# Query tiles of an expert-retrieval stage moved into row places, with their products one behind each group

### What does this kernel compute?

```python
def peer_ffn(x, wq, sub_keys, u_tab, v_tab):
    ...
    def block(xi):                       # 128 tokens
        qv = (xi @ wq).reshape(B, PEER_BLOCK, PEER_HEADS, 2, half)
        s = jnp.einsum('bthpc,hpnc->bthpn', qv, sub_keys).astype(jnp.float32)
        top_s, top_i = lax.top_k(s, K)   # K = 16, 8 heads
        ...
        best_s, best_j = lax.top_k(cand_s, K)
        expert = jnp.take_along_axis(cand_i, best_j, axis=-1)
        gate = jax.nn.softmax(best_s, axis=-1)
        act = jax.nn.gelu(jnp.einsum('btd,bthkd->bthk', xi, u_tab[expert]).astype(jnp.float32), approximate=False)
        return jnp.einsum('bthk,bthkd->btd', (gate * act).astype(xi.dtype), v_tab[expert])
```

### What was edited?

Tile 4 gets a place of its own as tile 3 has, so tiles 3 and 4 are loaded at the start; tiles 6, 7 and 5 then follow into the slots of tiles 0, 1 and 2. Gathers 9 and 10 (the first of these two places) wait for the jobs of tiles 3 and 4. The 11 places hold for the first 33 gathers instead of 44, and gather 33 waits for all 16 jobs instead of gather 44 for 14. Nine jobs run before the first group instead of ten, and one job follows each of the groups 0 to 6; the scores of heads 4 to 7 follow groups 1, 3, 5 and 7.

```diff
--- before.py
+++ after.py
@@ -2967,8 +2967,8 @@
     U = TT * PH
     ROWS = U * TOPK
     NS = 13
-    FEWER = 4 * (NS - 2)
-    FIRST = 10
+    FEWER = 3 * (NS - 2)
+    FIRST = 9
     GK = 4
     PARTS = TOPK // GK
     groups = []
@@ -3015,8 +3015,8 @@
 
         places = [flat(4), flat(5)] + [uv[:, n, :] for n in range(NS - 3)] + \
                  [spare[:, :, :].rearrange("p k t -> p (k t)")]
-        query = [query_tile(C, n) for n in (0, 1, 2)] + [places[NS - 1]] + [query_tile(C, n) for n in (0, 1, 2, 0)]
-        follows = {4: 0, 5: 1, 6: 2, 7: 4}
+        query = {n: query_tile(C, n) for n in range(PH)}
+        query[3], query[4] = places[NS - 2], places[NS - 1]
         place = [2 + j % (NS - 2) if j < FEWER else (j - FEWER) % NS for j in range(ROWS)]
         use = [place[:j + 1].count(place[j]) for j in range(ROWS)]
 
@@ -3039,9 +3039,9 @@
             @block.sync
             def _(sp):
                 sp.dma_start(keys[:, :, :], A["peer_keys"][l_, :, :, :]).then_inc(S["keys"], 16)
-                for n in range(WQ_AHEAD, PH):
-                    if n in follows:
-                        sp.wait_ge(S["job"], 2 * follows[n] + 2)
+                for n in (3, 4, 6, 7, 5):
+                    if n >= 5:
+                        sp.wait_ge(S["job"], 2 * (n % WQ_AHEAD) + 2)
                     sp.dma_start(query[n], A["peer_wq"][l_ * 8 + n, :, :]).then_inc(S[f"loaded{n}"], 16)
                 sp.wait_ge(S["dots"], ROWS)
                 for n in range(MIX_AHEAD):
@@ -3058,10 +3058,10 @@
                     g, k = j // TOPK, j % TOPK
                     if k == 0:
                         pool.wait_ge(S["found"], g + 1)
-                    if j == NS - 3:
-                        pool.wait_ge(S["job"], 8)
+                    if j in (NS - 4, NS - 3):
+                        pool.wait_ge(S["job"], 8 if j == NS - 4 else 10)
                     if j == FEWER:
-                        pool.wait_ge(S["job"], 14)
+                        pool.wait_ge(S["job"], JOBS)
                     if earlier(j) is not None:
                         pool.wait_ge(S["sums"], earlier(j) + 1)
                     pool.indirect_dma_start(
@@ -3130,10 +3130,10 @@
                                             row(j)[:, D + c * 512:D + (c + 1) * 512],
                                             start=(j % (PH * TOPK) == 0), stop=(j % (PH * TOPK) == PH * TOPK - 1))
                         ins.then_inc(S["sums"], 1)
-                    if q in (0, 3, 7, 11):
-                        scores(4 + (q + 1) // 4)
-                    if q % 2 == 0 and FIRST + q // 2 < JOBS:
-                        job(FIRST + q // 2)
+                    if q in (1, 3, 5, 7):
+                        scores(4 + q // 2)
+                    if FIRST + q < JOBS:
+                        job(FIRST + q)
                     if q == PH * PARTS + 14:
                         turn_back(0)
                 turn_back(1)
@@ -3183,7 +3183,7 @@
                                    ACT.Identity, scale=V["ln2_g"][:, k:k + 1], bias=V["ln2_b"][:, k:k + 1])\
                        .then_inc(S["out"], 1)
 
-                for j in range(FIRST - 2):
+                for j in range(FIRST - 1):
                     query_out(j)
                     if j in (1, 3):
                         rows_out(j // 2)
@@ -3203,14 +3203,10 @@
                         ins = act.activation(diag[:, q % 2, n, :], C.sq["ident"], ACT.Copy,
                                              scale=wts[:, q % 2, n:n + 1])
                     ins.then_inc(S["diag"], 1)
-                    if q == 0:
-                        query_out(FIRST - 2)
-                        scores_out(3)
-                        query_out(FIRST - 1)
-                    if q % 2 and FIRST + q // 2 < JOBS:
-                        query_out(FIRST + q // 2)
-                    if q in (1, 4, 8, 12):
-                        scores_out(4 + q // 4)
+                    if FIRST - 1 + q < JOBS:
+                        query_out(FIRST - 1 + q)
+                    if q in (0, 2, 4, 6, 8):
+                        scores_out(3 + q // 2)
                     if i == PARTS - 1 and g + 1 < U:
                         exp(g + 1)
                     if q == PH * PARTS + 6:
```

### What did one profiled run look like?

The page is one execution under the profiler, slowest core; times in us unless marked ns, Lnnn a source line. Parts: engine busy times, 40 slices in busy tenths (PEclk is TensorE's granted clock), DMA queues, the critical chain, the costliest instruction groups (busy, mean ns, idle before and its releaser), DMA issues. The chain is left out here.

```text
span 3103.3 us, 43469 instructions
## 1 busy us (share of the span) xinstructions
PE 2675.8 (86%) x16972; PEld 1879.2 (61%) x16972; DVE 1983.2 (64%) x4136; ACT 1176.2 (38%) x2222; POOL 666.0 (21%) x570
## 2 busy tenths in 40 slices
PE   7998888879999799989977787769998987787786
PEld 4895778768888689976433333328997643333332
DVE  3555656448999656555767777645655567667764
ACT  3333544337888544522222222234452222222222
POOL 0001000000003100003544444420000354444442
PEclk8997999989999999989999989989998999999989
DMA  6541000328999443328999999974332899999997
GB/s 266 229 178 43 4 3 3 116 96 305 373 376 369 180 155 122 136 112 350 420 420 420 420 421 420 421 318 159 123 136 109 339 420 420 420 420 421 420 420 319
DMA packets 120810, 838.21 MB, mean 270 GB/s; under 512 B 15382, under 2 KB 18232, under 8 KB 19480
## 3 DMA queue, kind: packets, MB, share of 16 engines
q0 software_dynamic: 77600, 564.43, 44.1%
q1 hardware_dynamic: 43000, 270.95, 23.2%
HBM read 834.02 MB, written 1.05 MB: 269 GB/s over the span
## 5 line engine op out<-in xcount | busy, mean ns | idle before, releaser
L3129 PE MATMUL bank<-uv_rows,peer_diag 128*128 128x512 f32 x1616 | 787.2, 641 | 190.4 <-ACT peer_diag L3203 190.1
L3129 PEld LDWEIGHTS bank<-uv_rows,peer_diag 128*128 128x128 f32 x1616 | 322.9, 205 | 640.6 <-issue 379.5
L3353 DVE CUSTOM_DVE_ANT_0 uv_rows<-uv_rows,ring 128x1024 f32<-128x1024 f32 x404 | 485.9, 1223 | 225.1 <-DMA uv_rows<-in_peer_uv,peer_index 224.9
L3067 POOL DMA_INDIRECT uv_rows<-in_peer_uv,peer_index x404 | 476.9, 1180 | 565.7 <-PE bank L3129 482.9
L1814 DVE TENSOR_TENSOR moe_halves<-ring,moe_halves 128x1024 fp32r<-128x1024 f32 x240 | 285.5, 1221 | 29.8 <-ACT moe_halves L1751 27.5
L3197 ACT ACTIVATE peer_gelu<-peer_act 128x4 f32<-128x4 f32 (+2 forms) x134 | 27.5, 205 | 701.3 <-DVE peer_act L3353 701.3
L1751 ACT ACTIVATE moe_halves<-ring 128x1024 fp32r<-128x1024 f32 x240 | 248.9, 1059 | 41.7 <-PE bank L155 41.6
L3203 ACT ACTIVATE peer_diag<-square,peer_wts 128x128 f32<-128x128 f32 x512 | 164.2, 390 | 257.3 <-DVE peer_wts L3360 244.4
L153 PE MATMUL bank<-x_halves,x_weights 128*128 128x256 f32 x800 | 235.4, 294 | 25.9 <-DVE x_weights L2599 23.4
L2599 DVE TENSOR_TENSOR x_weights<-ring,x_weights 128x1024 fp32r<-128x1024 f32 x116 | 140.6, 1224 | 159.5 <-ACT x_weights L2439 159.0
L154 PE MATMUL bank<-x_halves,x_weights 128*128 128x256 f32 x800 | 228.3, 285 | 0.0
(11 more groups left out here) (606 smaller groups left out, 5239.0 us busy)
## 6 DMA issues: line engine op xcount, KB each, us to landing
ring<-in_moe SPq DMA_DIRECT2D x96, 1024.0 KB, 5.1
ring<-in_w_in SPq DMA_DIRECT2D x83, 1024.0 KB, 5.1
ring<-in_mod_rows SPq DMA_DIRECT2D x16, 1024.0 KB, 4.8
ring<-in_peer_wq SPq DMA_DIRECT2D x14, 1024.0 KB, 6.7
ring<-in_w_out SPq DMA_DIRECT2D x12, 1024.0 KB, 6.7
ring<-in_mod_w SPq DMA_DIRECT2D x8, 1024.0 KB, 16.2
ring<-in_w_branch SPq DMA_DIRECT2D x8, 1024.0 KB
uv_rows<-in_peer_uv,peer_index POOLq DMA_INDIRECT x404, 17.2
```

Source lines behind the costliest of these rows:

```text
L3067: pool.indirect_dma_start(out=row(j), out_offset=None, in_=A["peer_uv"], in_offset=bass.IndirectOffsetOnAxis(ap=index[:, g, k:k + 1], axis ...
L3129: ins = pe.matmul(C.bank[2 * t + c][:, :], diag[:, q % 2, i, :], row(j)[:, D + c * 512:D + (c + 1) * 512], start=(j % (PH * TOPK) == 0), s ...
L3353: dve.tensor_tensor_reduce(u, u, xtok[:, t, :], 1.0, 0.0, ALU.mult, ALU.add, acts[:, g % 2, j % TOPK:j % TOPK + 1]).then_inc(S["dots"], 1)
```

### How long did it take before?

| | |
|---|---|
| median of 3 runs | 3105.09 us (3094.72 to 3107.47) |
| the profiled execution's time | 3105.09 us |
| its span | 3103.3 us |
| TensorE matmul busy | 2675.8 us, 86% |
| VectorE busy | 1983.2 us, 64% |
| ScalarE busy | 1176.2 us, 38% |
| GpSimd busy | 666.0 us, 21% |
| gathers (software queue) | 564.43 MB, 44.1% of 16 DMA engines' span |
| all DMA | 838.21 MB, mean 270 GB/s |

### What happened to the run time?

The edit cost 1.1% of the run time.

The changed kernel takes 3135.36 us (median, 3134.66 to 3138.8), the kernel before 3102.57 us beside it: a ratio of 1.011, 95% interval 1.0087 to 1.0134, or 33 us slower. The forecast was 3129 us, between 3110 and 3145, with a chance of 0.73 for slower.

The account below looks back on a forecast made before the run. The prediction took DMA gathers to bound the expert stage. Two gaps less the moved tile, 7 + 8.5 - 2.5 = 13 us per layer, gave 26 us for two; a little taken off, 3129 us, 8 in 10 between 3110 and 3145.

Parts of the forecast that it names:

- DMA bounds the stage, and time lost there is not won back: Expert stage of each layer: 256 gathers of 2.5 us at 420 GB/s fill the DMA; time left empty early stays lost.
- Gather 10 waits for a job behind the first group, 7 us of empty DMA: Start of each expert stage: gather 10 issued near 1452.7 us, issued rows moved by about 1447, DMA empty some 7 us.
- Gather 33 waits for the last job, 8 to 9 us: Later in each stage: job 15 done near 1519 us, rows up to 32 moved by about 1512, gap 8 to 9 us.
- A tile moved out of the full stretch gives back 2.5 us per layer: Query tile load issued at 1437.5 us leaves the full DMA stretch: 2.5 us less per layer.
- The queues may drain later than counted: DMA queues before both waits: a later drain than counted, for which a little was taken off the sum.
- The other side: Queue backlog covers both waits, so only the moved tile counts: 2 x 2.5 us less, or 3100 us.

### Why was the prediction right, and where its sum was off?

The words used here: a gather is one 1 MiB load of 128 rows issued by GpSimd, a job is one of the 16 blocks of query products on TensorE, a group is the sums of four gathered rows on TensorE, a place is one of the 13 buffers for gathered rows, and a gap is time in which the DMA engines stand empty.

The main cause of the 33 us is that two of the 256 in-order gathers of a layer were made to wait for query jobs which TensorE runs behind groups of sums, so that the DMA engines, the limit of this stage, ran empty for 6.7 us and again for 12.6 us in the first layer, and likewise in the second. With both waits taken away (the job that gather 10 waits for put back ahead of the first group, and gather 33 waiting only for its row) and all else of the change kept, the kernel took 3097.34 us against 3106.04 us for the kernel before, and the DMA share over the first layer's stage was 1.01.

1. "DMA bounds the stage, and time lost there is not won back": right. The share is about 1.01 at 420 GB/s in both kernels wherever there is no gap, and the stage of the first layer grew by 16.3 us, about the sum of the gaps (19.3 us) less one tile (2.5 us). All 13 places were in use 11 gathers earlier, and the rate behind the second gap was the same 420 GB/s: nothing was returned. The Trainium skill, page "DMA: Bandwidth & Descriptors", section "Bandwidth", puts the fabric's ceiling at 435 GB/s; the 420 GB/s of these traces lie 3% below it. The same section names about 358 GB/s per core as what the HBM side gives when both cores of an HBM domain stream. Here one core ran alone, and the trace of the changed kernel shows 420 GB/s over 535 us; the case of two cores no run here shows.

2. "Gather 10 waits for a job behind the first group, 7 us of empty DMA": right, with some luck in the size. It went out at 1451.1 us (forecast 1452.7), and 6.7 us stood empty. The forecast kept the first group where it was, 1440.1 to 1448.9 us. With one job fewer ahead of it the group began 2.8 us earlier (1437.3) but took 10.0 us instead of 8.8, with a granted clock of 0.64 to 0.68 from 1435 to 1445 us; and the DMA ran empty 1 us earlier than counted. These misses nearly cancelled. With only that job put back ahead of the first group the kernel took 3119.88 us, 13.8 us over the kernel before, and this gap was gone.

3. "Gather 33 waits for the last job, 8 to 9 us": the mechanism was right, the term was mis-sized; it measured 12.6 us. The last job ended near 1521.7 us, not at 1519, and the DMA ran empty near 1511 us, not at 1512. The count had let TensorE run group after group without a pause, but it stood 4.26 us before the third group (rows 8 to 11), whose rows were late because of the first gap; that group's first two rows then took 5.4 us, where two rows at the full clock take 3.6 (the granted clock was 0.71 from 1465 to 1470 us). The job that gather 10 waits for had ended some 1.6 us earlier than counted, which took off a part. So the gaps are not independent: without the first the second measured 11 us. With only the second wait removed the kernel took 3112.63 us, 6.6 us over the kernel before. In the kernel before, with only the use of all 13 places moved up to gather 33, so that this gather waited for a job, the cost was 10.8 us.

4. "A tile moved out of the full stretch gives back 2.5 us per layer": borne out, as far as shown. The kernel with both waits removed was 8.7 us faster than the one before (3.7 to 10.9) where 5 was expected; in its trace the first layer's stage was 3.2 us shorter and the second layer's gathers took 3.4 us less, so some 2 us of the 8.7 lie outside these stages. That kernel also spreads the jobs otherwise, so the gain is not shown to be the tile's alone.

5. "The queues may drain later than counted", for which the forecast was taken below its own sum of 3131 us: wrong, and it had no number behind it. Counted at the full rate they drained near 1446 and 1511 us, not later than the 1447 and 1512 counted, and the measured 3135.36 us lies above the sum. Against the kernel before as timed beside it (3102.57 us) the change cost 33 us, where 26 were summed and 24 forecast; the second gap, 4 us per layer larger than its term, makes up the difference to the sum.

6. The other side, that gathers already issued cover both waits, which would have given 3100 us: they did not. What was issued lasted 1446 - 1429.2 = 17 us after the last gather before the first wait and near 7 us after the last one before the second (1504.3 to 1511). The waits were 20.0 and 16.7 us of idle GpSimd.

The competing explanation, that TensorE becomes the limit because a job follows each of the first seven groups, was worth testing, as TensorE was busy in the whole of both gaps. It fell: with the same jobs behind groups 1 to 6, at 11.2 us per group with scores, the DMA was never empty once the waits were gone. In the kernel with only the second wait removed TensorE kept the order of the changed kernel in full, and that gap closed.

The Trainium skill, page "DMA: Bandwidth & Descriptors", section "Anatomy of one DMA — SWDGE (gpsimd) path", says that DMA engines do not wait on semaphores; the issuing sequencer waits before it dispatches. The trace agrees: GpSimd stood 16.66 us before gather 33, and gather 34 followed 1.24 us behind it, though the slot that 34 fills had its last reader, job 11, behind group 2 already: it was held up only by standing behind gather 33.

### What carries over to other kernels?

Where transfers are issued in order and are the limit, a wait added before one of them holds back all behind it, and costs the time from the moment the issued transfers are all moved to the moment the wait ends and data flow again. So reckon both moments, and tie the wait to the producer that ends before the backlog does: a buffer wanted earlier than its last reader runs makes a gap, while leaving it out of use a few steps longer cost nothing here: with 11 places for 11 more gathers the DMA stayed full. And a gap delays the rows that the next wait hangs on, so gaps further down are to be counted from the delayed order, not from that of the trace.

### What did the runs show of the hardware?

- After an empty stretch data flow again 1.6 to 1.7 us after the gather begins on GpSimd. Gather 10 began at 1451.10, and the share of 0.46 from 1450 to 1455 is 2.3 us of work, so it started at 1452.7; gather 33 began at 1521.93, and the share of 0.27 from 1520 to 1525 is 1.35 us, so 1523.65. In windows of half a us the engines stand at 0.00 until 1452.5 and until 1523.5. The two windows of the changed kernel:

```profile
1450.00:1455.00 5.00, 5.00 (x15) 2.51 (x14) 0.00 (x0) 0.38 (x1) 2.98 (x4) 1.00 0.46 134
...
1520.00:1525.00 5.00, 5.00 (x17) 2.91 (x16) 1.27 (x3) 3.26 (x5) 2.46 (x3) 1.00 0.27 66
```

- Where places are free, GpSimd mostly issues a 1 MiB gather every 1.24 us (0.94 us and 0.30 us idle; now and then one takes up to 2 us), half the 2.5 us that the DMA takes for one. So the queue fills again quickly, but what stood empty stays lost.
- The time of a group follows the granted clock: four rows took 7.0 us at 1.00 (2.4 GHz), and 8.8 to 10.0 us where TensorE had waited 2.3 to 4.1 us and a stretch in them showed 0.64 to 0.70, part of it at 1.2 GHz. The length of the wait alone does not tell which: after the same 2.32 us a group took 8.83 us in the kernel before (the granted clock 0.70 from 1500 to 1505 us) and 7.13 us in that kernel with its gather 33 made to wait for a job (1.00 from 1475 to 1485 us). The two rows, in this order:

```profile
1501.69 8.83 PE L3129 MATMUL bank<-uv_rows,peer_diag 128*128 128x512 f32 x16 [2.32 <-ACT peer_diag L3203]
...
1479.31 7.13 PE L3129 MATMUL bank<-uv_rows,peer_diag 128*128 128x512 f32 x16 [2.32 <-ACT peer_diag L3203]
```

The first group of the changed kernel took 10.04 us, and gather 10 waited for it.
